# Decoder layer: normed rows made in one VectorE operation and transposed by DMA instead of by TensorE

## Chip, cores and metric

The kernel runs on the 8 cores of one Trainium2 chip, one sequence of the batch on each core, with no traffic between cores. The metric is the device time of the slowest core, in microseconds. Before the change it is 1769.07 us (median of 3 runs, 1768.05 to 1770.04).

## What is computed

One decoder layer on x of 8 x 4096 x 1024 float32. Each core does this for its 4096 tokens (cut from the reference):

```python
xn = rms_norm(x, mix_norm)                          # x * rsqrt(mean(x*x) + eps) * g
q, k, v, cb, cc, cx, ga, gc = split(xn @ w_in + b_in)
attn = sliding_window_attention(q, k, v, sinks)     # window 128
conv = cb * causal_depthwise_conv(cc * cx, conv_w)
merged = sigmoid(ga) * (attn @ w_attn_branch) + sigmoid(gc) * (conv @ w_conv_branch)
h = x + merged @ w_out
hn = rms_norm(h, ffn_norm)
gate, val = split(causal_depthwise_conv(hn @ w_up, ffn_conv_w))
h = h + (silu(gate) * val) @ w_down
out = rms_norm(h, final_norm)
```

## The kernel before

The 4096 tokens are 8 tiles of T = 512 tokens, each of 4 subtiles of 128 rows (`s` = 0 to 3). The weights do not all fit in SBUF as bf16, so the program has two passes: the mixer for all 8 tiles with the mixer's weights in `W`, then the FFN for all 8 tiles, whose weights overwrite `W` during the last mixer tile. Between the passes h goes through memory as float32 (`h`), and the normed h as bf16, already transposed (`hT`). The last tile is `L` = 7.

**Every engine's order is written out by hand**; each waits on semaphores counted by the producer. PSUM has 8 banks given out in turn: `psum_order` lists all uses, and TensorE's `bank_free` waits until the use 8 places back was read.

TensorE, per mixer tile: the projections of q, k (L356), v (L431); then four rounds `c` of `cx`, `cc`, `cb` (L356), scores (L368), probabilities times v and their sums (L390); then eight gate rounds of `ga`, `gc` (L356), attention branch (L449), conv branch (L454); then the output projection `wout` (L399, 64 matmuls, four subtiles), which needs the 8 sums in `mergedT` that POOL makes (L860) from what DVE gated (L732) with ACT's sigmoids (L603). `cc` of round 1 takes the bank that `cb` of round 0 held, so it waits for DVE's L718, the end of a chain ACT L546 (exp of scores), ACT L579, DVE L704, POOL L847, DVE L709, L712, L718. All tensors that matmuls read hold features on the partitions.

How rows become such a tensor: ACT squares a subtile (L505, `x_square`, `h_square`; the sum goes to `ss`), POOL's `root` takes the power -0.5 (L796, L804, into `rs`), ACT scales the rows into `xsb` as bf16 (L511, `x_scale`, `h_scale`), TensorE transposes them in 8 blocks into a PSUM bank (`rows_transpose`, L348), and DVE multiplies by the norm's weights, a value per partition, on the way to SBUF: into `nT` for x (`x_rows`, L663), into `hT` for h (`h_rows`, L672). There are 32 groups of 8 transposes for x and 32 for h. Those for x of the next tile stand between the subtiles of `wout`; those for h of a tile stand in the first four gate rounds of the next tile, or in the FFN's first tile for tile L. `nT` is single: x of the next tile may be written once `gc` of gate round 7 has been computed.

SP issues the plain DMAs in one order: x in (L932), h out (L938), hT out (L942), and in the FFN h in (L964), `hnT` in (`load_hn`, L952, 1 MB, into the place of `nT`), out (L970). POOL issues the weights, float32 in memory and cast to bf16 on the way: `load_up(j)` (L783, two items, 22 of them) and `load_down(n)` (L788). In tile L they follow as slots come free; `load_down(5)` to `(7)` come at step j = 11 of the FFN's first tile.

FFN, per tile: 22 steps `j` of two up projections (L483), ACT L633, DVE L755, ACT L620, POOL L898, then 176 down matmuls (L412), DVE L766 and L770. `load_hn(t + 1)` waits for the last up projection of tile t, so it has the down projection's time.

Of the kernel before, what the change touches and what calls it, by code (L numbers as in the profile page):

```python
# [13 lines left out]
T = 512  # L14
# [8 lines left out]
C_G1 = 34  # L23
C_G2 = 42
C_CW = 50
C_FW = 62
C_SK = 194
C_BV = 198
C_GF = 326
NCST = 1350  # L30
# [33 lines left out]
def psum_order(ntiles):  # L64

    order = [("nx", 0, s) for s in range(NSUB)]
    for t in range(ntiles):
# [13 lines left out]
        for c in range(8):  # L81
            order.extend([("ga", t, c), ("gc", t, c), ("ab", t, c), ("vb", t, c)])
            if t > 0 and c < 4:
                order.append(("hx", t - 1, c))
        for s in range(NSUB):
            if s == 3 and t + 1 < ntiles:
                order.append(("nx", t + 1, 3))
            order.extend([("wo", t, s, 0), ("wo", t, s, 1)])
            if s < 3 and t + 1 < ntiles:
                order.append(("nx", t + 1, s))  # L90
    for t in range(ntiles):
        for j in range(22):
            order.extend([("up", t, 2 * j), ("up", t, 2 * j + 1)])
            if t == 0 and j in (2, 4, 6, 8):
                order.append(("hx", ntiles - 1, (j - 2) // 2))
# [17 lines left out]
def build_nc(ntiles):  # L113
# [11 lines left out]
    hT_d = nc.dram_tensor("hT", [4 * ntiles, 128, 1024], BF16).ap()  # L125
# [3 lines left out]
    with ExitStack() as ctx:  # L129
# [17 lines left out]
        cst = sb("cst", [128, NCST], F32)  # L147
# [12 lines left out]
        tmp = [sb("tmp%d" % i, [128, 512], F32) for i in range(6)]  # L160
        X = sb("X", [128, 8, D], F32)
# [45 lines left out]
        xs_done = newsem("xs_done")  # L207
# [10 lines left out]
        nT_done = newsem("nT_done")  # L218
        hT_done = newsem("hT_done")
# [25 lines left out]
        cst_in = newsem("cst_in")  # L245
        cbf_in = newsem("cbf_in")
# [5 lines left out]
        hT_out = [newsem("hT_out%d" % i) for i in range(2)]  # L252
# [36 lines left out]
        def bank_free(pe, key):  # L289
# [45 lines left out]
        def tensor_program(pe):  # L335
# [5 lines left out]

            def rows_transpose(key, n):
                s = key[2]
                pe.wait_ge(xs_done, n)
                bank_free(pe, key)
                pbf = bank(key).bitcast(BF16)
                for kc in range(8):
                    ins = pe.transpose(pbf[:, kc * 128:(kc + 1) * 128], xsb[s][:, kc * 128:(kc + 1) * 128], ident)  # L348
                ins.then_inc(full(key)[0], 1)
# [67 lines left out]
            pe.wait_ge(cbf_in, 16)  # L417
            pe.wait_ge(set_done, 3)
            for s in range(NSUB):
                rows_transpose(("nx", 0, s), n_row("x", 0, s))  # L420
            for t in range(ntiles):
                pe.wait_ge(nT_done, 4 * t + 4)
# [18 lines left out]
                for c in range(8):  # L441
# [14 lines left out]
                    if t > 0 and c < 4:  # L456
                        rows_transpose(("hx", t - 1, c), n_row("h", t - 1, c))
# [9 lines left out]
                for s in range(1, NSUB):  # L467
                    if t < L:
                        rows_transpose(("nx", t + 1, s - 1), n_row("x", t + 1, s - 1))
                        if s == 3:  # L470
                            rows_transpose(("nx", t + 1, 3), n_row("x", t + 1, 3))
                    for hh in range(2):
                        wout(t, s, hh, range(8))
            for t in range(ntiles):
                pe.wait_ge(hn_in, 16 * (t + 1))
                for j in range(22):
                    for m in (2 * j, 2 * j + 1):
# [4 lines left out]
                        for kc in range(8):  # L482
                            ins = pe.matmul(bank(key), W[:, m, kc * 128:(kc + 1) * 128], hnT[:, :, kc, :], start=kc == 0, stop=kc == 7)  # L483
                        ins.then_inc(full(key)[0], 1)
                    if t == 0 and j in (2, 4, 6, 8):
                        s = (j - 2) // 2
# [640 lines left out]
```

## Time and profile before

| | |
|---|---|
| median of 3 runs | 1769.07 us (1768.05 to 1770.04) |
| the profiled execution's own time | 1768.53 us |
| its span, slowest core | 1767.0 us (cores 1761.8 to 1767.0) |
| granted TensorE clock, all cores | 0.991 to 0.995 of full |
| TensorE busy | 1695.2 us, 96% |
| VectorE, ScalarE, GpSimd busy | 942.1, 796.4, 595.6 us |
| mixer pass | to 845 us; tiles 1 to 6 take 101.2 to 103.1 us each |
| FFN pass | 845 us to the end |

The page gives shares over the whole span. The program is a sequence of stages, so the reading goes by stretches: where TensorE stood, and for whom. A matmul row's duration is its latency; from start to start of neighbouring rows one reads what it occupies.

### The profile page before, as it was taken

The numbers are of one execution on the slowest core, as the hardware profiler recorded it, in microseconds if no ns is written. First come the engines' busy times: TensorE is split into PE (matmuls) and PEld (weight loads), VectorE is DVE, ScalarE is ACT, GpSimd is POOL, SyncE is SP. The second block draws the span as 40 slices with busy tenths as digits, with TensorE's granted clock in tenths as the row PEclk, the third lists the DMA queues.
The fourth block names the chain that finished last, engine by engine and source line by source line (L and its number), as shares of the span: only waits on it lengthen the run. The fifth ranks groups of instructions, "written<-read, shape, count | busy, mean of one in ns | idle before, by whom it ended". The sixth has DMA issues, their size and how long they took to land.

```text
span 1767.0 us, 29092 instructions; the slowest of 8 cores (1761.8 to 1767.0 us)
## 1 busy us (share of the span) xinstructions
PE 1695.2 (96%) x8394; PEld 780.3 (44%) x8506; DVE 942.1 (53%) x1256; ACT 796.4 (45%) x1596; POOL 595.6 (34%) x964
## 2 busy tenths in 40 slices
PE   4999999999999999989999999999999999999998
PEld 2444444444444444434444444444444444444443
DVE  1535354453535445353773855738647476474672
ACT  3545454544546454452652534515435254253451
POOL 3323333222323223244341433414324244242341
PEclk9999999999999999999999999999999999999999
DMA  9941020202102020159951012011120120201201
GB/s 168 188 109 44 31 89 25 96 19 67 38 34 85 24 96 22 51 82 178 224 99 70 31 37 84 2 60 60 34 87 1 54 67 25 94 3 48 72 1 49
DMA packets 43323, 116.97 MB, mean 66 GB/s; under 512 B 3488, under 2 KB 3616, under 8 KB 43168
## 3 DMA queue, kind: packets, MB, share of 16 engines
q1 hardware_dynamic: 27552, 84.69, 14.2%
q0 software_dynamic: 15616, 30.41, 11.2%
q8 instruction: 74, 1.21, 0.3%
q14 instruction: 81, 0.66, 0.1%
HBM read 103.55 MB, written 41.94 MB: 82 GB/s over the span
## 4 chain that ended last, share of the span: by engine, by line
PE 83%; issue 5%; ACT 4%; DVE 3%; POOL 2%; DMA 2%; ACTq 0%; POOLq 0%; SPq 0%; DVEq 0%
PE ps L483 34%; PE ps L356 19%; PE ps L412 17%; PE ps L399 4%; ACT s_tmp L603 2%; PE ps L454 2%; PE ps L449 2%; PE ps L348 2%; PE ps L390 1%; DVE s_tmp L732 1%; DVE s_tmp L709 1%; DMA s_hnT<-hT 1%; DMA s_X<-x 1%; PE ps L368 1%; POOL s_rs L804 1%
## 5 line engine op out<-in xcount | busy, mean ns | idle before, releaser
L483 PE MATMUL ps<-s_hnT,s_W 128*128 128x512 bf16 x2816 | 609.7, 379 | 1.6 <-DMA s_hnT<-hT 1.6
L755 DVE SCALAR_TENSOR_TENSOR s_tmp<-ps,s_cst,s_tmp 128x511 f32<-128x511 f32 x704 | 478.5, 743 | 120.4 <-POOL s_tmp L906 102.1
L356 PE MATMUL ps<-s_nT,s_W 128*128 128x512 bf16 x2072 | 481.0, 385 | 26.7 <-DVE s_AC L718 20.5
L483 PEld LDWEIGHTS ps<-s_hnT,s_W 128*128 128x128 bf16 x2816 | 275.3, 98 | 333.1 <-issue 2.0
L633 ACT ACTIVATE s_tmp<-ps,s_cst 128x512 f32<-128x512 f32 x352 | 241.1, 687 | 224.7 <-PE ps L483 219.5
L356 PEld LDWEIGHTS ps<-s_nT,s_W 128*128 128x128 bf16 x2112 | 204.1, 99 | 281.8 <-issue 59.7
L898 POOL TENSOR_TENSOR s_actT<-s_tmp,s_tmp 128x512 bf16<-128x512 f32 x176 | 224.3, 1275 | 134.7 <-ACT s_tmp L620 130.7
L732 DVE TENSOR_TENSOR s_tmp<-ps,s_tmp 128x512 f32<-128x512 f32 x128 | 85.1, 689 | 223.9 <-ACT s_tmp L603 137.7
L860 POOL TENSOR_TENSOR s_mergedT<-s_tmp,s_tmp 128x512 bf16<-128x512 f32 x64 | 81.0, 1265 | 257.3 <-DVE s_tmp L732 253.7
L505 ACT ACTIVATE s_tmp<-s_X 128x1024 bf16<-128x1024 f32 x32 | 33.8, 1057 | 252.5 <-DVE s_X L766 252.5
L796 POOL TENSOR_SCALAR s_va<-s_ss 128x1 f32<-128x1 f32 x96 | 18.4, 192 | 369.8 <-ACT s_tmp L505 256.2
L603 ACT ACTIVATE s_tmp<-ps,s_cst 128x512 f32<-128x512 f32 x128 | 83.6, 681 | 99.4 <-PE ps L356 92.9
L906 POOL TENSOR_TENSOR s_tmp<-s_tmp,s_fx 128x2 f32<-128x2 f32 x308 | 60.2, 197 | 192.6 <-ACT s_tmp L633 191.1
L620 ACT ACTIVATE s_tmp<-s_tmp 128x512 f32<-128x512 f32 x176 | 110.6, 628 | 28.5 <-DVE s_tmp L755 28.5
L399 PE MATMUL ps<-s_W,s_mergedT 128*128 128x512 bf16 x503 | 114.8, 379 | 7.7 <-POOL s_mergedT L860 7.2
L766 DVE TENSOR_TENSOR s_X<-ps,s_X 128x512 f32<-128x512 f32 x64 | 43.9, 691 | 144.2 <-PE ps L412 143.2
L505 ACT ACTIVATE s_xsb<-s_X 128x1024 bf16<-128x1024 f32 x64 | 67.4, 1054 | 93.5 <-DVE s_X L682 85.7
L511 ACT ACTIVATE s_xsb<-s_X,s_rs 128x1024 bf16<-128x1024 f32 x64 | 72.0, 1140 | 79.7 <-POOL s_rs L804 79.7
L546 ACT ACTIVATE s_PT<-ps 128x512 bf16<-128x512 f32 x126 | 65.1, 602 | 86.8 <-PE ps L368 86.7
L813 POOL TENSOR_TENSOR s_PT<-s_PT,s_cbf 128x1024 bf16<-128x1024 bf16 x31 | 68.4, 2208 | 98.7 <-ACT s_PT L546 98.7
L412 PE MATMUL ps<-s_W,s_actT 128*128 128x512 bf16 x376 | 91.6, 379 | 0.4
L770 DVE SCALAR_TENSOR_TENSOR s_X<-s_X,s_rs,s_cst 128x1024 f32<-128x1024 f32 x32 | 41.1, 1285 | 87.3 <-POOL s_rs L804 87.3
(75 smaller groups left out, 1470.9 us busy)
## 6 DMA issues: line engine op xcount, KB each, us to landing
s_X<-x SPq DMA_DIRECT2D x32, 512.0 KB, 6.3
h<-s_X SPq DMA_DIRECT2D x32, 512.0 KB, 2.6
s_X<-h SPq DMA_DIRECT2D x32, 512.0 KB, 8.2
out<-s_X SPq DMA_DIRECT2D x32, 512.0 KB, 2.6
s_W<-wst POOLq DMA_DIRECT2D x24, 512.0 KB, 15.3
s_W<-wst POOLq DMA_DIRECT2D x12, 768.0 KB, 32.3
hT<-s_hT SPq DMA_DIRECT2D x32, 256.0 KB, 2.0
s_hnT<-hT SPq DMA_DIRECT2D x8, 1024.0 KB, 5.8
```

The source lines that it names most:

```text
L356: ins = pe.matmul(bank(key), ap[:, kc * 128:(kc + 1) * 128], nT[:, kc, :], start=kc == 0, stop=kc == 7)
L399: ins = pe.matmul(bank(key), mergedT[:, kc, s * 128:(s + 1) * 128], W[:, NI_MIX + kc, hh * 512:(hh + 1) * 512], start=kc == 0, stop=kc == 7)
L412: ins = pe.matmul(bank(key), actT[:, j, s * 128:(s + 1) * 128], ap[:, hh * 512:(hh + 1) * 512], start=j == 0, stop=j == 21)
L483: ins = pe.matmul(bank(key), W[:, m, kc * 128:(kc + 1) * 128], hnT[:, :, kc, :], start=kc == 0, stop=kc == 7)
L505: act.activation(out=junk, in_=src, func=AF.Square, scale=1.0 / 32.0, accum_out=ss[:, col:col + 1]).then_inc(sq_done, 1)
L603: act.activation(out=tmp[(2 * c + i) % 6][:], in_=bank(key), func=AF.Sigmoid, bias=cc(C_BIAS + ITEMS[18 + 3 * c + i][2]), scale=1.0).then_ ...
L620: act.activation(out=tmp[2 * j % 6][:], in_=tmp[2 * j % 6][:], func=AF.Silu).then_inc(silu_done, 1)
L633: act.activation(out=tmp[m % 6][:], in_=bank(key), func=AF.Identity, scale=cc(C_FW + m * 3 + 2)).then_inc(fa_done, 1)
L732: dve.tensor_tensor(out=x[:], in0=bank((kind, t, c)), in1=x[:], op=ALU.mult).then_inc(gm_done, 1)
L755: dve.scalar_tensor_tensor(out=a[:, lo:T], in0=bank(("up", t, m))[:, 0:T - lo], scalar=cc(C_FW + m * 3 + kk), in1=a[:, lo:T], op0=ALU.mult ...
L860: pool.tensor_tensor(out=mergedT[:, c, :], in0=tmp[2 * c % 6][:], in1=tmp[(2 * c + 1) % 6][:], op=ALU.add).then_inc(mg_done, 1)
L898: pool.tensor_tensor(out=actT[:, j, :], in0=tmp[2 * j % 6][:], in1=tmp[(2 * j + 1) % 6][:], op=ALU.mult).then_inc(act_done, 1)
```

## The change

The norm's weights become rows: `G1` (mix_norm, later final_norm) and `G2` (ffn_norm), float32, the same on all 128 partitions, each loaded by a DMA of 512 KB. `cst` shrinks from 1350 to 310 columns. DVE makes a normed subtile of bf16 rows in one operation, X times `rs` times `G1` or `G2`. ACT's L511 and TensorE's L348 with their PSUM banks are gone. x rows are transposed by SP's DMA from `xsb` to `nT` (SBUF to SBUF, 256 KB each). h rows are stored as rows (`hn`), and the load into `hnT` transposes (memory to SBUF, 1 MB).

```diff
             def x_rows(t, s):
-                key = ("nx", t, s)
-                dve.wait_ge(*full(key))
-                if t > 0:
-                    dve.wait_ge(*full(("gc", t - 1, 7)))
-                dve.tensor_tensor(out=nT[:, :, s * 128:(s + 1) * 128],
-                                  in0=bank(key).bitcast(BF16).rearrange("p (k t) -> p k t", k=8),
-                                  in1=cc(C_G1, 8).unsqueeze(2).to_broadcast([128, 8, 128]), op=ALU.mult).then_inc(nT_done, 1)
+                r = row_slot(t, s)
+                dve.wait_ge(rs_done, n_row("x", t, s))
+                dve.wait_ge(x_in[r], 16 * (t // 2 + 1))
+                if t == 1:
+                    dve.wait_ge(nT_in[s], 16)
+                elif t > 1:
+                    dve.wait_ge(hn_out[s], 16 * (t - 1))
+                dve.scalar_tensor_tensor(out=xsb[s][:], in0=X[:, r, :], scalar=rs[:, s:s + 1], in1=G1[:],
+                                         op0=ALU.mult, op1=ALU.mult).then_inc(xs_done, 1)
...
+                dve.wait_ge(rs_done, n_row("h", t, s))
+                dve.wait_ge(h_done, 8 * t + 2 * s + 2)
+                if t < L:
+                    dve.wait_ge(nT_in[s], 16 * (t + 2))
...
             for t in range(ntiles):
+                if t > 0:
+                    for s in range(NSUB):
+                        h_rows(t - 1, s)
                 dve.wait_ge(*full(("v", t)))
...
-                    if t > 0 and c < 4:
-                        h_rows(t - 1, c)
+                    if t < L and 3 <= c <= 6:
+                        x_rows(t + 1, c - 3)
                 for s in range(NSUB):
-                    if t < L and s > 0:
-                        x_rows(t + 1, s - 1)
-                        if s == 3:
-                            x_rows(t + 1, 3)
                     wout(t, s)
+                    if t == L and s > 0:
+                        h_rows(L, s - 1)
+            h_rows(L, 3)
...
-                        for j in {0: (7, 8, 9), 1: (10, 11), 2: (12,), 3: (13, 14), 4: (15,), 5: (16, 17), 6: (18,), 7: (19, 20)}[c]:
+                        for j in {0: (7, 8, 9), 1: (10, 11), 2: (12,), 3: (13, 14)}.get(c, ()):
                             load_up(j)
                 for s in range(NSUB):
                     root("h", t, s)
-            load_up(21)
+            pool.wait_ge(hn_in, 16)
+            for j in range(15, 22):
+                load_up(j)
...
+            def turn_x(t, s):
+
+                sp.wait_ge(xs_done, n_row("x", t, s))
+                if t > 0:
+                    sp.wait_ge(*full(("gc", t - 1, 7)))
+                sp.dma_start_transpose(out=nT[:, :, s * 128:(s + 1) * 128], in_=xsb[s][:]).then_inc(nT_in[s], 16)
+
+            def store_hn(t, s):
+                sp.wait_ge(xs_done, n_row("h", t, s))
+                r0 = t * T + s * 128
+                sp.dma_start(out=hn_d[r0:r0 + 128, :], in_=xsb[s][:]).then_inc(hn_out[s], 16)
...
-                for i in range(2):
-                    sp.wait_ge(hT_out[i], 16 * 2 * (t + 1))
-                sp.dma_start(out=hnT[:].rearrange("p s k t -> p s (k t)"),
-                             in_=hT_d[4 * t:4 * t + 4].rearrange("s p n -> p s n")).then_inc(hn_in, 16)
+                for s in range(NSUB):
+                    sp.wait_ge(hn_out[s], 16 * (t + 1))
+                sp.dma_start_transpose(out=hnT[:], in_=hn_d[t * T:(t + 1) * T, :]).then_inc(hn_in, 16)
```

TensorE now waits for the four `nT_in` before the projections of a tile. The squares' unneeded products go into `PT` instead of `xsb`. Order on the engines at the two places that matter:

TensorE, end of a mixer tile and start of the next (L399 and L380 are the output projection, L356 and L337 the projections), before:

```order
L454 MATMUL ps<-s_AC,s_W 128x512 x4
L399 MATMUL ps<-s_W,s_mergedT 128x512 x16
L348 MATMUL ps<-s_cbf,s_xsb_73 128x128 x8
L399 MATMUL ps<-s_W,s_mergedT 128x512 x16
L348 MATMUL ps<-s_cbf,s_xsb_74 128x128 x8
L399 MATMUL ps<-s_W,s_mergedT 128x512 x16
L348 MATMUL ps<-s_cbf,s_xsb_75 128x128 x8
L348 MATMUL ps<-s_cbf,s_xsb_76 128x128 x8
L399 MATMUL ps<-s_W,s_mergedT 128x512 x16
L356 MATMUL ps<-s_nT,s_W 128x512 x40
```

and now:

```order
L433 MATMUL ps<-s_AC,s_W 128x512 x4
L380 MATMUL ps<-s_W,s_mergedT 128x512 x64
L337 MATMUL ps<-s_nT,s_W 128x512 x40
L410 MATMUL ps<-s_W,s_nT 128x128 x32
L349 MATMUL ps<-s_QT,s_KT 128x512 x4
```

The 32 transposes are gone, and the 64 output matmuls stand in one piece between the gates and the next tile's projections.

VectorE at the same place (L682 and L636 add the output projection to x, L694 and L653 take v out of PSUM), before:

```order
L732 TENSOR_TENSOR s_tmp_59<-ps,s_tmp_59 128x512
L682 TENSOR_TENSOR s_X<-ps,s_X 128x512 x2
L663 TENSOR_TENSOR s_nT<-ps,s_cst 128x8x128
L682 TENSOR_TENSOR s_X<-ps,s_X 128x512 x2
L663 TENSOR_TENSOR s_nT<-ps,s_cst 128x8x128
L682 TENSOR_TENSOR s_X<-ps,s_X 128x512 x2
L663 TENSOR_TENSOR s_nT<-ps,s_cst 128x8x128 x2
L682 TENSOR_TENSOR s_X<-ps,s_X 128x512 x2
L694 TENSOR_TENSOR s_Vt<-ps,s_cst 128x512
L655 TENSOR_TENSOR s_PT_70<-s_PT_70,s_cbf 128x1024
L704 SCALAR_TENSOR_TENSOR s_CX_67<-ps,s_cst,s_tmp_56 128x512
```

and now, from gate round 6 on:

```order
L616 SCALAR_TENSOR_TENSOR s_xsb_77<-s_X,s_rs,s_G_62 128x1024
L691 TENSOR_TENSOR s_tmp_58<-ps,s_tmp_58 128x512
L691 TENSOR_TENSOR s_tmp_59<-ps,s_tmp_59 128x512
L636 TENSOR_TENSOR s_X<-ps,s_X 128x512 x8
L626 SCALAR_TENSOR_TENSOR s_xsb_74<-s_X,s_rs,s_G_78 128x1024
L626 SCALAR_TENSOR_TENSOR s_xsb_75<-s_X,s_rs,s_G_78 128x1024
L626 SCALAR_TENSOR_TENSOR s_xsb_76<-s_X,s_rs,s_G_78 128x1024
L626 SCALAR_TENSOR_TENSOR s_xsb_77<-s_X,s_rs,s_G_78 128x1024
L653 TENSOR_TENSOR s_Vt<-ps,s_cst 128x512
L605 TENSOR_TENSOR s_PT_71<-s_PT_71,s_cbf 128x1024
L663 SCALAR_TENSOR_TENSOR s_CX_68<-ps,s_cst,s_tmp_56 128x512
```

The next tile's x rows are made in gate rounds 3 to 6 instead of between the output additions, and the finished tile's h rows right before v instead of in the next gate rounds.

## Rows read from the trace of the kernel before

**Rows 1.** Page, parts 1 and 3: busy us (share); SP's queue: packets, MB, share

```profile
PE 1695.2 (96%) x8394; PEld 780.3 (44%) x8506; DVE 942.1 (53%) x1256; ACT 796.4 (45%) x1596; POOL 595.6 (34%) x964
...
q1 hardware_dynamic: 27552, 84.69, 14.2%
```

**Rows 2.** Waits, waiter <- releaser: us in total, times, longest us

```profile
PE ps L356 <- DVE s_AC L718: 20.5, 7, 3.6
...
PE ps L399 <- POOL s_mergedT L860: 7.2, 7, 1.3
...
PE ps L483 <- DMA s_hnT<-hT: 1.6, 1, 1.6
```

**Rows 3.** Timeline of PE, FFN's first tile: start us, us, instruction

```profile
855.41 0.61 PE L348 MATMUL ps<-s_cbf,s_xsb 128*128 128x128 bf16 x8
855.86 7.07 PE L483 MATMUL ps<-s_hnT,s_W 128*128 128x512 bf16 x32
862.77 0.61 PE L348 MATMUL ps<-s_cbf,s_xsb 128*128 128x128 bf16 x8
```

**Rows 4.** Timeline, end of mixer tile 1 (in brackets: idle before, releaser)

```profile
207.80 3.62 PE L356 MATMUL ps<-s_nT,s_W 128*128 128x512 bf16 x16
...
212.36 1.15 ACT L511 ACTIVATE s_xsb<-s_X,s_rs 128x1024 bf16<-128x1024 f32 x1 [3.35 <-POOL s_rs L804]
...
212.98 3.19 PE L399 MATMUL ps<-s_W,s_mergedT 128*128 128x512 bf16 x14
...
214.54 1.29 DVE L732 TENSOR_TENSOR s_tmp<-ps,s_tmp 128x512 f32<-128x512 f32 x2 [4.72 <-ACT s_tmp L603]
...
217.38 0.59 PE L399 MATMUL ps<-s_W,s_mergedT 128*128 128x512 bf16 x2 [1.21 <-POOL s_mergedT L860]
```

**Rows 5.** Timeline, start of mixer tile 2; and a table load of tile 1

```profile
239.49 2.17 ACT L511 ACTIVATE s_xsb<-s_X,s_rs 128x1024 bf16<-128x1024 f32 x2
240.47 0.90 PE L368 MATMUL ps<-s_QT,s_KT 64*128 64x512 bf16 x4
...
241.68 1.28 ACT L546 ACT_TABLE_LOAD   x1
...
248.56 2.13 POOL L813 TENSOR_TENSOR s_PT<-s_PT,s_cbf 128x1024 bf16<-128x1024 bf16 x1
248.64 2.59 DVE L709 SCALAR_TENSOR_TENSOR s_tmp<-s_CX,s_cst,s_tmp 128x512 f32<-128x512 f32 x1 [1.11 <-POOL s_tmp L847]
...
253.16 3.61 PE L356 MATMUL ps<-s_nT,s_W 128*128 128x512 bf16 x15 [2.83 <-DVE s_AC L718]
...
172.82 1.28 ACT L603 ACT_TABLE_LOAD   x1 [0.98 <-DVE s_AC L724]
```

**Rows 6.** Windows of PE after such a wait: us, busy, granted clock, DMA share, GB/s

```profile
354.60:357.60 3.00, 2.73 (x7) 0.50 0.02 5
```

**Rows 7.** Page, part 6: DMA issues, KB each, us to landing

```profile
hT<-s_hT SPq DMA_DIRECT2D x32, 256.0 KB, 2.0
s_hnT<-hT SPq DMA_DIRECT2D x8, 1024.0 KB, 5.8
```

**Rows 8.** Landing of load_hn(0), issued at 828.5 us beside weights, min/median/max

```profile
DMA to landing us min/median/max: 16.2/16.2/16.2
```

**Rows 9.** Windows of 5 us with the last ten down items on the DMA engines

```profile
890.00:895.00 5.00, 5.00 (x25) 1.00 0.16 16
895.00:900.00 5.00, 5.00 (x25) 1.00 1.08 172
...
910.00:915.00 5.00, 5.00 (x25) 1.00 0.15 28
```

**Rows 10.** Page, part 5: a VectorE operation of the new one's form

```profile
L770 DVE SCALAR_TENSOR_TENSOR s_X<-s_X,s_rs,s_cst 128x1024 f32<-128x1024 f32 x32 | 41.1, 1285 | 87.3 <-POOL s_rs L804 87.3
```

**Rows 11.** Timeline, start of the program

```profile
21.50 0.55 POOL L804 TENSOR_TENSOR s_rs<-s_va,s_mhalf 128x1 f32<-128x1 f32 x1
...
28.21 4.00 PE L356 MATMUL ps<-s_nT,s_W 128*128 128x512 bf16 x9 [1.90 <-DVE s_nT L663]
```

More of the change, by code:

```diff
@@ L22 @@
 C_BIAS = 0
[L23 to L30, printed above, removed]
+C_CW = 34
+C_FW = 46
+C_SK = 178
+C_BV = 182
+C_G1 = 310
+C_G2 = C_G1 + D
+C_GF = C_G2 + D
+NCST = C_GF + D
 def item_table():
@@ L64, in psum_order @@
 def psum_order(ntiles):
-    order = [("nx", 0, s) for s in range(NSUB)]
+    order = []
     for t in range(ntiles):
@@ L251, in build_nc @@
         h_out = [newsem("h_out%d" % i) for i in range(8)]
-        hT_out = [newsem("hT_out%d" % i) for i in range(2)]
+        nT_in = [newsem("nT_in%d" % i) for i in range(4)]
+        hn_out = [newsem("hn_out%d" % i) for i in range(4)]
         hn_in = newsem("hn_in")
@@ L340, in weights @@
                 return W[:, i, :]
[L342 to L349, printed above, removed]
             def project(t, it):
@@ L482, in tensor_program @@
                         for kc in range(8):
-                            ins = pe.matmul(bank(key), W[:, m, kc * 128:(kc + 1) * 128], hnT[:, :, kc, :], start=kc == 0, stop=kc == 7)
+                            ins = pe.matmul(bank(key), W[:, m, kc * 128:(kc + 1) * 128], hnT[:, kc, :], start=kc == 0, stop=kc == 7)
                         ins.then_inc(full(key)[0], 1)
-                    if t == 0 and j in (2, 4, 6, 8):
-                        s = (j - 2) // 2
-                        rows_transpose(("hx", L, s), n_row("h", L, s))
                 pe.wait_ge(act_done, 22 * t + 19)
@@ L552, in scalar_program @@
                 x_square(0, s)
-            for s in range(NSUB):
-                x_scale(0, s)
             act.wait_ge(sk_done, 1)
@@ L910, in gpsimd_program @@
                     if t == 0 and j == 11:
-                        pool.wait_ge(*full(("hx", L, 3)))
+                        for s in range(NSUB):
+                            pool.wait_ge(hn_out[s], 16 * ntiles)
                         load_down(5)
-                        for i in range(2):
-                            pool.wait_ge(hT_out[i], 16 * 2 * ntiles)
+                        pool.wait_ge(xs_done, n_row("h", L, 3))
                         load_down(6)
@@ L981, in sync_program @@
                         store_h(t - 1, s)
+                    for s in range(NSUB):
+                        store_hn(t - 1, s)
                 if t < L:
```

134 lines of the change are left out of this document (51 added, 83 removed).

## The prediction

> **What bounds the kernel now.** The page comes first: TensorE is busy for 96% of the span [rows 1], so time is won where it does less, or where one of its waits ends. The list of waits, read for PE alone, names three that last [rows 2]: seven of 2.8 to 3.6 us for L718 (one at each start of mixer tiles 1 to 7), seven of about 1 us for L860 (the sums, in the output projection), and one of 1.6 us for `hnT` before the FFN. The timeline of PE gives the transposes' price: the 32 matmuls behind a group of eight start 0.45 us after it, though the group's row says 0.61 (latency), and the next group starts 6.91 us later, 0.216 us a matmul [rows 3]. The timelines of a tile's end and start show who is late there [rows 4, 5]. The windows with granted clocks show what a wait costs afterwards [rows 6], and the DMA views what room the new transfers have [rows 7 to 9].
>
> **Part by part.** The sum is made against the profiled execution, 1768.53 us, which is 0.5 us under the median of 1769.07.
>
> *Transposes on TensorE.* 64 groups go. The four at the program's start belong to the start, below. The other 60 stand in an unbroken row of matmuls: 60 x 0.45 = **27.0 us**. TensorE is the bound there, so all of it counts.
>
> *The wait for the sums.* At the end of tile 1, ACT's last scaling waits 3.35 us for POOL's power and starts at 212.36; the two sigmoids of gate round 7 stand behind it, DVE's gating starts at 214.54 after waiting for them, and TensorE loses 1.21 us at 217.38 [rows 4]. Without the scaling ACT has only sigmoids and squares, whose input is there, so gating follows TensorE's own banks (the last at about 213.1, the start of L399 at 212.98 and its latency). The last sum would be there about 215.2, before 216.2, where the 14 matmuls end [rows 4]. The new VectorE work for this round, `x_rows(t+1, 3)`, falls in round 6 and costs 1.285 us, the time of L770, which has its form [rows 10]; a round lasts 24 x 0.216 = 5.2 us and holds two gatings (1.29 us together) beside it. All seven waits go: **7.2 us**.
>
> *The wait for L718.* At the start of tile 2 ACT does its two late scalings from 239.49 to 241.66, then loads its table for 1.28 us, then the exps [rows 5]. Without them it waits for the first scores, which TensorE starts at 240.47 (first bank about 240.9), and only then loads the table: another row of this trace has 0.98 us of idle ahead of a table load, so the load stands behind the wait [rows 5]. The exps start about 0.8 us earlier, not 2.2. Behind them L709 took 2.59 us, because POOL's mask (L813) started 0.08 us before it and held it up [rows 5]; 0.8 us earlier it gets in ahead, but then L712, which also reads two SBUF tensors, meets that mask. I take 1.0 us of each wait: 7 x 1.0 = **7 us**. The bounds are 0 (the collision only moves) and 20.5 (all of it goes). DVE's four h rows now stand ahead of v: 4 x 1.285 = 5.1 us from about the last output addition on, while v comes 40 + some matmuls, over 9 us, into the tile. Covered.
>
> *Clock.* After such a wait some tiles run at 0.50 of the full clock, the 1.2 GHz level, for a while: 3.0 us in one [rows 6], in which half the work is lost, 1.5 us. Shorter waits should spare some of these. I take **1.5 us** in all, between 0 and 7 x 1.5 = 10.
>
> *Transposing x by DMA.* SP may issue when `gc` of round 7 is done, 211.4 [rows 4]. Until the next tile's projections TensorE has 8 + 64 matmuls, 72 x 0.216 = **15.5 us**; in that time four DMAs of 256 KB must land. No row has a transposing DMA. The near rows: 256 KB out takes 2.0 us alone, 1 MB in takes 5.8 us [rows 7], and the same 1 MB took 16.2 us beside a full queue of weights [rows 8]. Between tiles 1 and 6 no weights flow, so I take the 5.8 us for the four together, 6 to 8 with the queue's issuing, and the work is hidden. The bounds: hidden, or 16.2 - 15.5 = 0.7 us on each of seven tiles (5 us), and the rival below for more. What speaks against that is in the first rival.
>
> *`hnT`.* Its load for t > 0 has the down projection to hide in, 176 x 0.216 = 38 us against 5.8. The first has 15.5 us, too; before, it took 16.2 beside the weights [rows 8] and cost 1.6 us [rows 2]. Seven weight loads now wait for it, so it should land in time: **1.6 us**.
>
> *Weights put off.* POOL issues `load_up(15)` to `(21)`, 14 items, only after the roots of h, some 3 us after the FFN's start. The last ten down items ran for about 16 us at a full DMA share [rows 9], 1.6 us an item. So 14 up and the first 12 down items take 42 us, SP's traffic (4 MB of h, hn and `G1`, at 0.142 x 1767 / 84.69 = 3.0 us per MB [rows 1]) 12 more, and the last ten items 16: done about 73 us into the FFN. The down projection begins after 44 x 8 x 0.216 = 76 us. Nothing, but thin; up to 6 us if the share is worse.
>
> *Start.* `G1` takes the room that `cst` gives back (0.5 MB). The last power is there at 22.05 [rows 11]; DVE makes the row in 1.3 us, and the transposing DMA takes 2 to 6 us beside weights: 25.4 to 29.4 against 28.21 [rows 11]. **0**, between -2.8 and +1.2.
>
> *No price.* ACT loses 64 x 1.1 us, covered elsewhere by its idle time; DVE's 64 operations of 1.2 us become 64 of 1.285; in the FFN's first step DVE is late by a row or two, and the banks give it over 10 us.
>
> Sum: 27.0 + 7.2 + 7 + 1.5 + 1.6 = 44.3 us. 1768.53 - 44.3 = 1724.2, with 0.5 for the median **1725 us**. About 0.2% (3.5 us) is what a measurement here tells from no change.
>
> **Rivals.**
>
> *A: the crossbar is slow, and the wait takes the place of the transposes.* The point from which it decides is 15.5 us for four transposing DMAs; every microsecond over it is lost seven times. The kernel breaks even at 44.3 / 7 = 6.3 us over it. If 256 KB takes what 1 MB of plain data takes, 5.8 us, four take 23.2: 7.7 over, and 1.5 for the clock after an idle of that length, 9.2 x 7 = 64 us, so 1725 + 64 = **1789 us**. For it: every block crosses partitions, and nothing in this trace does. Against: fourfold is much, beside any plain DMA that ran without a full queue. The Trainium skill (VectorE: DVE Perf Modes, The three transpose paths) gives 1309 ns for a 128x128 block by DMA and 390 ns on TensorE, and its rules name TensorE where PSUM will do; eight such blocks in a row would be an estimate, by that page, of 10.5 us for each 256 KB, 42 for a tile, and some 195 us more in all. No row here shows whether blocks overlap.
>
> *B: only the work goes, not the waits.* TensorE is faster, so the chains that made it wait are as late as before relative to it. Then L718's wait stays, the clock too, and half of the sums': 27.0 + 3.6 + 1.6 = 32.2, **1737 us**. For it: the collision with the mask. Against: ACT's part is really shorter.
>
> *C: L718's wait vanishes.* Nothing is blocked by the mask: 20.5 and about 3 of clock in place of 7 and 1.5, **1710 us**. Tile 0, which has no late scalings, shows no such wait, but it has no table load either.
>
> *D: the weights are late* for the down projection, 6 to 15 us once: **1731 to 1740 us**.
>
> **How the numbers follow.** The forecast has 0.48, B 0.14, C 0.13, D 0.08 and A 0.17: 0.04 of A with some 6 us over per tile, which ends within 0.2% of before, and 0.13 with more. So faster by over 0.2%: 0.83; within: 0.04; slower: 0.13. The range runs from just under C, 1708, to 1755, where B and D come together with the 5 us of a nearly hidden transpose; outside lie A's 0.17 and the chance of more gain than C.
>
> **What would show it.** Right: tiles 1 to 6 of 95 to 97 us, between 101.2 and 103.1 now; four transposing DMAs of a tile landed within 15 us of issue; no PE wait for `nT` or `hnT`; the wait for the sums gone from the list; that for L718 near 1.8 us each; DMA done before the first down matmul. Wrong: PE waiting for a DMA into `nT` seven times (A); waits of 2.8 us as before (B) or none (C); PE waiting for `WDx` or `WDr` (D).

## The result and the profile after

The changed kernel takes 1742.3 us (median of 4 runs, 1741.72 to 1742.87), against 1769.55 us for the kernel before in the same comparison: a ratio of 0.9847, with a 95% interval of 0.983 to 0.9864. That is 27 us faster; 44 were forecast, and the range held it. All times here are of executions in which no die ran at a lowered clock.

The page of the changed kernel, parts 1, 3 and 5:

```profile
span 1741.3 us, 28005 instructions; the slowest of 8 cores (1736.4 to 1741.3 us)
...
PE 1656.2 (95%) x7838; PEld 749.6 (43%) x7994; DVE 947.6 (54%) x1256; ACT 733.2 (42%) x1532; POOL 606.8 (35%) x964
...
DMA packets 106343, 126.33 MB, mean 73 GB/s; under 512 B 70224, under 2 KB 70480, under 8 KB 106192
```

TensorE's busy time fell by 39 us and ScalarE's by 63, against [rows 1], yet the span fell by only 25.7 (the two profiled executions, 1767.0 and 1741.3 us). The new thing is in the last row: 70,224 packets of under 512 B, where the page of before counts 3,488. The transposing DMAs move 16.8 MB in these.

Its waits of PE (waiter, releaser: us in total, times, longest):

```profile
PE ps L337 <- DMA s_nT<-s_xsb: 48.9, 1, 48.9
PE ps L337 <- DVE s_AC L677: 17.1, 7, 3.4
PE ps L337 <- issue: 3.2, 19, 0.2
```

L677 is the L718 of before. Beside [rows 2], the wait for the sums (7.2 us) and that for `hnT` (1.6) are gone, and the seven at a tile's start fell only from 20.5 to 17.1. At the top stands a wait of 48.9 us: the program's start, where before the first projection began at 28.21 [rows 11]. The chain that ended last says what it consists of (start, us, what):

```profile
4.00 20.07 DMA s_X<-x
27.88 20.81 DMA s_nT<-s_xsb
48.93 11.40 PE ps L337 x40
```

One DMA of 256 KB took 20.81 us. The timeline of the start shows what surrounds it:

```profile
17.95 2.48 DVE L616 SCALAR_TENSOR_TENSOR s_xsb<-s_X,s_rs,s_G 128x1024 bf16<-128x1024 f32 x2 [17.95 <-DMA s_G<-cst]
19.33 11.60 SPq L905 DMA_TRANSPOSE s_nT<-s_xsb  x4
...
24.15 1.06 ACT L475 ACTIVATE s_PT<-s_X 128x1024 bf16<-128x1024 f32 x1 [1.84 <-DMA s_X<-x]
...
25.80 0.55 POOL L762 TENSOR_TENSOR s_rs<-s_va,s_mhalf 128x1 f32<-128x1 f32 x1
26.47 9.31 POOL L736 DMA_DIRECT2D s_W<-wst  x12
26.52 1.28 DVE L616 SCALAR_TENSOR_TENSOR s_xsb<-s_X,s_rs,s_G 128x1024 bf16<-128x1024 f32 x1 [1.71 <-POOL s_rs L762]
```

The last power is there at 26.35 (25.80 + 0.55), 4.3 us later than before. POOL, which holds its weight loads back until x is in, issues the next twelve from 26.47 on, and the last of the four transposing DMAs is issued at 27.88, 1.4 us after the first of them. The first three landed in 3.7 to 7.2 us after the start of their issue, as all landings here are counted. In the window from 28.00 to 48.90 the DMA engines are at a share of 0.99 with 152 GB/s, and PE has nothing.

The stages add up:

| | before | after | difference |
|---|---|---|---|
| start to first projection | 28.21 | 48.93 | +20.7 |
| first projection to FFN | 816.85 | 772.00 | -44.9 |
| FFN to the end | 921.9 | 920.4 | -1.6 |

The middle is the forecast's subject. The end of tile 1 and the start of tile 2:

```profile
226.16 6.48 SPq L905 DMA_TRANSPOSE s_nT<-s_xsb  x4
...
227.64 13.98 PE L380 MATMUL ps<-s_W,s_mergedT 128*128 128x512 bf16 x63
...
241.45 8.80 PE L337 MATMUL ps<-s_nT,s_W 128*128 128x512 bf16 x39
...
252.49 1.28 ACT L509 ACT_TABLE_LOAD   x1 [1.40 <-PE ps L349]
...
259.45 0.75 DVE L668 SCALAR_TENSOR_TENSOR s_tmp<-s_CX,s_cst,s_tmp 128x512 f32<-128x512 f32 x1 [1.11 <-POOL s_tmp L805]
...
259.84 2.35 POOL L771 TENSOR_TENSOR s_PT<-s_PT,s_cbf 128x1024 bf16<-128x1024 bf16 x1 [0.43 <-ACT s_PT L509]
260.31 2.42 DVE L671 SCALAR_TENSOR_TENSOR s_tmp<-s_CX,s_cst,s_tmp 128x512 f32<-128x512 f32 x1
...
263.80 3.61 PE L337 MATMUL ps<-s_nT,s_W 128*128 128x512 bf16 x15 [2.31 <-DVE s_AC L677]
```

The output projection is one run without a wait for the sums. Its four transposing DMAs are issued from 226.16 to 232.64 and land 3.0 to 3.4 us after each issue begins (the last begins at 231.4), so all are there some 8.3 us after the first was issued, and TensorE needs them after 15.3. The table load stands behind the wait for the scores. And as forecast, L668 (the L709 of before) now gets in ahead of POOL's mask at 0.75 us, while L671 runs into it and takes 2.42.

### The profile page after: what moved, and what is told of

Its sections match the earlier page's. It is cut to its first block, busy times and chain, and to the rows that moved or that the text cites. A ratio compares the mean times of both kernels' runs of the same rounds, so it can differ in the third digit from the quotient of the medians.

```text
span 1741.3 us, 28005 instructions; the slowest of 8 cores (1736.4 to 1741.3 us)
## 1 busy us (share of the span) xinstructions
PE 1656.2 (95%) x7838; PEld 749.6 (43%) x7994; DVE 947.6 (54%) x1256; ACT 733.2 (42%) x1532; POOL 606.8 (35%) x964
## 2 busy tenths in 40 slices
DMA packets 106343, 126.33 MB, mean 73 GB/s; under 512 B 70224, under 2 KB 70480, under 8 KB 106192
## 4 chain that ended last, share of the span: by engine, by line
PE 92%; DMA 2%; DVE 2%; issue 2%; ACT 1%; POOL 0%; SPq 0%; DVEq 0%; POOLq 0%; ACTq 0%
PE ps L456 35%; PE ps L337 24%; PE ps L393 17%; PE ps L380 6%; PE ps L428 3%; PE ps L433 3%; PE ps L371 1%; DMA s_nT<-s_xsb 1%; DMA s_X<-x 1%; PE ps L349 1%; DVE s_tmp L671 1%; PE ps L410 1%; ACT s_PT L509 1%; DVE s_tmp L668 0%; DVE s_AC L677 0%
## 5 line engine op out<-in xcount | busy, mean ns | idle before, releaser
L337 PE MATMUL ps<-s_nT,s_W 128*128 128x512 bf16 x2073 | 475.8, 383 | 70.4 <-DMA s_nT<-s_xsb 48.9
L337 PEld LDWEIGHTS ps<-s_nT,s_W 128*128 128x128 bf16 x2112 | 204.5, 99 | 328.7 <-issue 97.4
L583 ACT ACTIVATE s_tmp<-ps,s_cst 128x512 f32<-128x512 f32 x352 | 241.2, 687 | 223.6 <-PE ps L456 216.6
L561 ACT ACTIVATE s_tmp<-ps,s_cst 128x512 f32<-128x512 f32 x128 | 87.2, 687 | 174.0 <-PE ps L337 173.9
L754 POOL TENSOR_SCALAR s_va<-s_ss 128x1 f32<-128x1 f32 x96 | 22.9, 238 | 366.8 <-ACT s_tmp L475 256.5
L570 ACT ACTIVATE s_tmp<-s_tmp 128x512 f32<-128x512 f32 x176 | 110.7, 629 | 28.5 <-DVE s_tmp L713 28.5
L475 ACT ACTIVATE s_PT<-s_X 128x1024 bf16<-128x1024 f32 x64 | 67.4, 1053 | 115.9 <-DVE s_X L636 100.6
L380 PE MATMUL ps<-s_W,s_mergedT 128*128 128x512 bf16 x504 | 111.4, 379 | 0.4
L616 DVE SCALAR_TENSOR_TENSOR s_xsb<-s_X,s_rs,s_G 128x1024 bf16<-128x1024 f32 x32 | 41.0, 1285 | 98.4 <-POOL s_rs L762 80.4
L728 DVE SCALAR_TENSOR_TENSOR s_X<-s_X,s_rs,s_G 128x1024 f32<-128x1024 f32 x32 | 41.1, 1285 | 87.1 <-POOL s_rs L762 87.1
```

Source lines behind the costliest of these rows:

```text
L337: ins = pe.matmul(bank(key), ap[:, kc * 128:(kc + 1) * 128], nT[:, kc, :], start=kc == 0, stop=kc == 7)
L380: ins = pe.matmul(bank(key), mergedT[:, kc, s * 128:(s + 1) * 128], W[:, NI_MIX + kc, hh * 512:(hh + 1) * 512], start=kc == 0, stop=kc == 7)
L475: act.activation(out=junk, in_=src, func=AF.Square, scale=1.0 / 32.0, accum_out=ss[:, col:col + 1]).then_inc(sq_done, 1)
L561: act.activation(out=tmp[(2 * c + i) % 6][:], in_=bank(key), func=AF.Sigmoid, bias=cc(C_BIAS + ITEMS[18 + 3 * c + i][2]), scale=1.0).then_ ...
L570: act.activation(out=tmp[2 * j % 6][:], in_=tmp[2 * j % 6][:], func=AF.Silu).then_inc(silu_done, 1)
L583: act.activation(out=tmp[m % 6][:], in_=bank(key), func=AF.Identity, scale=cc(C_FW + m * 3 + 2)).then_inc(fa_done, 1)
```

## The experiments

Theory Q, for the start: the transposing DMA is slow because it shares the DMA engines with the twelve weight loads; by itself it is fast everywhere. Rival: the first tile's transposes are slow for another reason. Theory M, for the wait at a tile's start: the mask's collision and the table load make it; rival: the chain would be late without them.

**e1_hold.** POOL's weight loads of tile 0 wait until x is transposed:

```diff
             for s in range(NSUB):
-                pool.wait_ge(x_in[s], 16)
+                pool.wait_ge(nT_in[s], 16)
             for n in range(4, len(MIX_LOADS)):
```

> POOL issues the twelve large mixer loads and the two of the output projection only after the four transposing DMAs of x of tile 0 have landed, not after x has. Theory Q (the last transposing DMA took 20.8 us from issue to landing because it shared the DMA engines with the weights' queue): it lands about 3.5 us after its issue, the first projection starts near 31.5 us in place of 48.9, and the time falls by 12 to 17 us to 1725 to 1730 us; what is lost of that is weights that arrive later for tile 0. Rival R (the first use of the crossbar, or a transposing DMA from SBUF to SBUF at this place, is slow in itself): the first projection stays near 48 us and the time does not fall.

Measured: 0.9765 of before (0.9747 to 0.9782), 1727.4 to 1728.5 us. Its waits of PE:

```profile
PE ps L337 <- DMA s_nT<-s_xsb: 30.3, 1, 30.3
PE ps L337 <- DVE s_AC L677: 17.1, 7, 3.4
PE ps L380 <- DMA s_W<-wres: 2.1, 1, 2.1
```

No transposing DMA of the start now takes over 7.8 us on any core, and the first projection begins at 30.31: 18.6 us come back, 2.1 of them lost again because the later weights make the output projection wait, and 14 are left in the time. Q holds.

**e2_undo_put_off.** Q has a second place, which the change itself had covered. Here the weight loads of the FFN go back to where they stood before the change, so that `hnT` is loaded beside them:

```diff
-                        for j in {0: (7, 8, 9), 1: (10, 11), 2: (12,), 3: (13, 14)}.get(c, ()):
+                        for j in {0: (7, 8, 9), 1: (10, 11), 2: (12,), 3: (13, 14), 4: (15,), 5: (16, 17), 6: (18,), 7: (19, 20)}[c]:
                             load_up(j)
...
-            pool.wait_ge(hn_in, 16)
-            for j in range(15, 22):
-                load_up(j)
+            load_up(21)
```

> The weight loads of the FFN stand where they stood before the change, and POOL waits for nothing before the last of them, so the transposing load of hnT for the first FFN tile (1 MB, from memory) runs beside a full queue of weights. Theory Q1 (a transposing DMA is cut into small packets and each queue gives up one packet in turn, so beside the weights it crawls): 1 MB has four times the packets of one x subtile, which took 20.8 us, so it lands some 60 to 80 us after its issue or when the weights run out, and the FFN starts 40 to 60 us late: 1780 to 1800 us. Rival Q2 (the bytes are shared evenly, as with the plain 1 MB load that took 16.2 us beside weights before the change): it lands 16 to 20 us after issue, the FFN starts 1 to 5 us later than now, 1743 to 1747 us.

Measured: 1.0036 (1.0025 to 1.0047), about 1772 to 1779 us, slower than before. Waits of PE, the row of SP's queue, and the landing of `hnT` (min/median/max over the eight tiles), on the slowest core:

```profile
PE ps L337 <- DMA s_nT<-s_xsb: 45.3, 1, 45.3
PE ps L456 <- DMA s_hnT<-hn: 35.4, 1, 35.4
...
797.64 33.27 SPq L918 DMA_TRANSPOSE s_hnT<-hn  x1
...
DMA to landing us min/median/max: 6.0/6.2/50.3
```

The same 1 MB takes 6.2 us alone and 50.3 beside weights; before, the untransposed MB took 16.2 [rows 8]. SP's queue was held by it for 33.27 us. The cores differ: four had it after 20.2 to 24.9 us, with spans of 1744.9 to 1749.9, and four after 41.0 to 50.3, with spans of 1763.2 to 1770.8. So the 60 to 80 us expected by packets were reached on no core, and the 16 to 20 us expected by bytes at most nearly. The four slow ones are those where this DMA was issued first, at 797.6 to 800.3 against 801.8 to 803.2 on the others; why that matters is open. What follows for the change: putting the weights off is not a detail of it. Without that the whole gain is gone.

**e3_mask_later.** Theory M. POOL's second mask of a tile waits until DVE has done L668 and L671 of the first round:

```diff
                     if c < 3:
+                        if c == 0:
+                            pool.wait_ge(cvt_done, 8 * t + 2)
                         mask_before(t, c + 1)
```

> POOL's mask of the second block of scores in each tile (the first after the first conv round) waits until VectorE's second conv operation of that round is done. Nothing else changes. Theory M (VectorE's L671, 2.42 us in place of 0.75, is held up because POOL's mask reads SBUF first): it takes 0.75 us, TensorE's wait for the end of that chain falls from 2.4 us a tile to 0.8, seven times, so 10 to 12 us less than the changed kernel, 1730 to 1732 us. Rival N (the operation waits for something else, or the mask, now 1 us later, makes probabilities times v late): the wait stays or moves, and the time is within 3 us of 1742.

Measured: 0.9747 (0.9726 to 0.9768), 1724.7 to 1724.8 us. The wait of PE, and all 32 of L671 (ns, min/median/max):

```profile
...
PE ps L337 <- DVE s_AC L677: 5.3, 7, 1.5
...
L671 DVE SCALAR_TENSOR_TENSOR s_tmp<-s_CX,s_cst,s_tmp x32: 750/751/753, 67.6 to 748.2; 128x512 f32<-128x512 f32 x32
```

No L671 is slow any more, and 11.8 us of wait went, as expected. The time is 5 us under the 1730 to 1732 that were expected, and that is about what the clock gave, as an estimate: the mean granted clock of the slowest core rose from 0.996 to 0.999, and 0.4% of 1741 us is 7.0, 0.1% of 1723 is 1.7.

**e4_table_early.** The other half of M. ACT exponentiates 128x4 values that nobody reads, after the last k and ahead of the wait for the scores, so that its table is loaded by then:

```diff
                                scale=1.0).then_inc(qk_done, 1)
+                if t > 0:
+                    act.activation(out=dm[:], in_=cc(C_SK, 4), func=AF.Exp)
                 scores(t, 0)
```

> ScalarE does one exp of 128 x 4 constants right after it has moved k out of PSUM, in tiles 1 to 7, so that the table of exp is loaded while the first scores are still being computed; the result is not used. Theory T (the table load stands behind the wait for the scores and is part of the chain that TensorE waits for): the exps of the scores start some 1.2 us earlier; VectorE's L663 is then bound by its own bank and gains 0.9 us, which takes L671 out of the mask's way, so the wait of 2.4 us a tile nearly goes: 12 to 17 us less than the changed kernel, 1725 to 1730 us. Rival U (only the 0.9 us arrive, the collision stays): 6 us less, 1736 us.

Measured: 0.9734 (0.9713 to 0.9755), about 1722 us. In its timeline at the same place (lines lie 1 to 3 further down):

```profile
246.01 1.28 ACT L532 ACT_TABLE_LOAD   x1
...
247.41 2.06 ACT L510 ACTIVATE s_PT<-ps 128x512 bf16<-128x512 f32 x4
...
254.26 0.75 DVE L674 SCALAR_TENSOR_TENSOR s_tmp<-s_CX,s_cst,s_tmp 128x512 f32<-128x512 f32 x1
254.74 2.26 POOL L774 TENSOR_TENSOR s_PT<-s_PT,s_cbf 128x1024 bf16<-128x1024 bf16 x1 [1.37 <-ACT s_PT L510]
```

The exps start when the scores are there, the chain is about 1.3 us earlier, and DVE's second operation (L674 here) starts 0.48 us before the mask and takes 0.75 us; one wait of 2.1 us is left of seven. The gain, 20 us, is more than the 12 to 17 expected. So most of the wait can be had from either end, 11.8 us by the mask and 15.0 by the table: the collision needs the table load's delay.

**e5_hold_table.** e1 and e4 together.

> The edits of e1 and e4 together. They act at different places (the start of the program; the start of tiles 1 to 7), so their gains should add: 14.5 and 20 us from the changed kernel's 1742, so 1707 to 1710 us. If they share something, it is less, and the wait for the output projection's weights in tile 0 (2.1 us in e1) will show it.

Measured: 0.9666 (0.965 to 0.9681), about 1709 us (1707.6 to 1711.4). The waits of PE that are left:

```profile
PE ps L338 <- DMA s_nT<-s_xsb: 30.3, 1, 30.3
PE ps L381 <- DMA s_W<-wres: 3.9, 1, 3.9
...
PE ps L338 <- DVE s_AC L680: 2.1, 1, 2.1
```

The gains add. No other kernel of the study is faster: 33 us under the changed one and 60 under before.

**e6_act_back.** Theory S: ACT's scalings, not TensorE's transposes, made the waits, so with dummy scalings on ACT the waits return while the transposes stay gone. Rival: the waits became shorter because the transposes went, and stay as they are. ACT gets four scalings of a G row (as x's, in rounds 3 to 6) and two (as h's late ones, before the scores) in each of seven tiles, 42 in all (the expectation's count is too high), written where nobody reads:

```diff
                         x_square(t + 1, c - 2)
+                    if t < L and 3 <= c <= 6:
+                        spare("x", t + 1, c - 3)
...
                                scale=1.0).then_inc(qk_done, 1)
+                if t > 0:
+                    spare("h", t - 1, 2)
+                    spare("h", t - 1, 3)
+                    act.wait_ge(dm_done, dm[0])
                 scores(t, 0)
```

> The changed kernel with ScalarE's 56 scalings of tiles 1 to 7 put back at their old places (four in gate rounds 3 to 6, two after k), each waiting for the same power and taking the same time, but reading a constant and writing where the squares' unneeded products go. Nothing waits for them. Theory S (the two waits became shorter because ScalarE lost this work): the wait for the sums comes back with about 1 us a tile, 7 us, and that for the end of the first conv round rises from 2.4 to about 2.9 us a tile, so 1750 to 1753 us. Rival V (the waits became shorter through the transposes' absence on TensorE): the waits stay as they are, 1742 to 1744 us.

Measured: 1.0006 (0.9995 to 1.0017), about 1770 us: 28 us more than the changed kernel, and as long as before. Its waits of PE, and where the FFN begins:

```profile
PE ps L338 <- DMA s_nT<-s_xsb: 47.8, 1, 47.8
PE ps L338 <- DVE s_AC L696: 20.5, 7, 3.6
PE ps L381 <- POOL s_mergedT L837: 12.7, 7, 2.1
PE ps L372 <- ACT s_PT L522: 4.0, 6, 0.7
...
848.28 1.89 PE L457 MATMUL ps<-s_hnT,s_W 128*128 128x512 bf16 x8
```

The wait at a tile's start is to the digit that of before [rows 2]. The wait for the sums is not: 12.7 against 7.2. In gate rounds 3 to 6 of tile 1 ACT's scalings start 5.75 us apart (5.66 before), each waiting for a power that POOL makes behind the last sum, while TensorE's rounds start 5.18 apart; before, TensorE had a group of transposes more in round 3 as well. So ACT falls behind by some 0.6 us in each of these rounds, where it was 0.5 before. Against the changed kernel: 3.4 + 12.7 + 4.0 us of waits and 7 of clock (0.992 against 0.996), 27 of the 27.1 by which the spans differ. So S is right in its direction and its size was too small by a factor of three (28 us against 8 to 11).

That the total is that of before is no proof that the transposes were worth nothing. This kernel also pays for the start of the changed one, 47.8 us against 28.21, and that has nothing to do with ACT. From the first projection to the FFN it takes 800.5 us, against 816.85 before and 772.00 in the changed kernel. So of the 44.9 us that this stretch gained, 16.4 stay with 42 of ACT's 64 scalings put back, and 28.5 needed ACT's part: by the mechanism of rival B of the prediction, and more than the 12.1 us that B took off.

**e7_hold_more.** e5, and only two weight loads ahead of the hold in place of four, for the 4.3 us by which x is late:

```diff
-            for n in range(4):
+            for n in range(2):
                 load_mixer(n)
...
-            for n in range(4, len(MIX_LOADS)):
+            for n in range(2, len(MIX_LOADS)):
                 load_mixer(n)
```

> As e5, and POOL issues only the first two mixer loads (two items of 256 KB as bf16) before x of tile 0 is transposed, all others after. Theory Q: x arrives sooner (by about 9 us in place of 22) and the transposing DMAs run beside nothing, so the first projection starts near 20 us in place of 30. The weights then arrive at about 1.65 us an item while TensorE uses one in 1.73 us, so they just keep ahead: 1698 to 1703 us. Rival W (the weights' arrival is the bound of tile 0, and what the start wins is lost in waits for weights): no faster than e5.

Measured: 0.9683 (0.9669 to 0.9696), about 1712 us, 3 us slower than e5. Waits of PE:

```profile
PE ps L338 <- DMA s_nT<-s_xsb: 26.4, 1, 26.4
PE ps L338 <- DMA s_W<-wst: 4.9, 3, 3.4
PE ps L381 <- DMA s_W<-wres: 4.3, 1, 4.3
```

The last x is squared from 17.96 us on in place of 23.32, so x shares the DMA engines with the weights, too. But the 4 us won are given back to the same weights, which come later: tile 0 is bounded by them. The DMA engines are at a share of 0.70, 0.75 and 0.53 in the three windows of 5 us from 15 to 30, against 1.05, 1.10 and 0.86 in e5: holding more back leaves them partly idle, and the weights pay for it. The 1698 to 1703 us expected were not reached.

**e8_double_turn.** How far is the hidden transpose from being exposed (rival A)? Each transposing DMA of x in tiles 1 to 7 is issued twice, the first time into `QT`, which is free then:

```diff
+                        if g == 0:
+                            for s in range(NSUB):
+                                act.wait_ge(dt_in[s], 16 * t)
...
                 if t > 0:
                     sp.wait_ge(*full(("gc", t - 1, 7)))
+                    if s >= 2:
+                        sp.wait_ge(dt_in[s - 2], 16 * t)
+                    sp.dma_start_transpose(out=QT[:, 2 * (s % 2):2 * (s % 2) + 2, :].rearrange("p a (b c) -> p (a b) c", c=128), in_=xsb[s][:]).then_inc(dt_in[s], 16)
                 sp.dma_start_transpose(out=nT[:, :, s * 128:(s + 1) * 128], in_=xsb[s][:]).then_inc(nT_in[s], 16)
```

> In tiles 1 to 7 every transposing DMA of x is issued twice, the first copy into the place of q, which nothing reads then; so 8 in place of 4 lie between the last gate and the next tile's projections. SP issues one in 1.62 us and the last lands 3.3 us after its issue, so four end 9 us after the gate and eight 16 us after it, where TensorE has 15.3 us of matmuls. Theory (the transposes of x are hidden with 6 us to spare, and the point from which they cost is where the prediction put it): TensorE waits 1 to 3 us at each of seven tiles, 1749 to 1765 us. Rival (they overlap, or something else bounds them): no wait, 1742 us; or far more than 3 us a tile if the rate falls when more are queued.

Measured: 0.9848 (0.9834 to 0.9862), 1741.2 to 1741.6 us: no cost, where 1749 to 1765 us were expected. The first and the last of eight, and the next projections:

```profile
225.49 1.51 SPq L911 DMA_TRANSPOSE s_QT<-s_xsb  x1
...
235.38 1.30 SPq L912 DMA_TRANSPOSE s_nT<-s_xsb  x1
...
240.38 4.91 PE L338 MATMUL ps<-s_nT,s_W 128*128 128x512 bf16 x22
```

Eight are issued in 11.2 us, 1.4 each, and each lands within 3.4 us of its issue's start. The last lands 3.1 us after its issue began, 13.0 us after the first was issued, inside the 14.9 to the projections. Twice the work still fits, with 1.9 us to spare, so rival A was at least a factor of two away.

**e9_g2_late.** e5, with `G2` loaded after tile 0 instead of during it, if it is this DMA that makes the weights late by 3.9 us:

```diff
-            dve.wait_ge(g2_in, 16)
             for t in range(ntiles):
+                if t == 1:
+                    dve.wait_ge(g2_in, 16)
...
-            sp.dma_start(out=G2[:], in_=cst_d[:, C_G2:C_G2 + D]).then_inc(g2_in, 16)
...
+                if t == 0:
+                    sp.dma_start(out=G2[:], in_=cst_d[:, C_G2:C_G2 + D]).then_inc(g2_in, 16)
```

> As e5, and the 512 KB of G2 are loaded after the first tile instead of at the start, where they stand in the DMA engines' way while the last mixer weights are late (3.9 us in e5, after which the clock is at 0.50 for about 5 us). Theory: those weights come 1.5 to 2 us earlier, the wait falls to about 2 us and the slow stretch is shorter: 1704 to 1707 us against 1708.5 of e5. Rival: the wait is set by the weights' own queue, or G2 now comes late for the h rows of tile 0: no change, or slower.

Measured: 0.9665 (0.9652 to 0.9678), 1709.1 to 1711.3 us, the same as e5; the wait is 0.7 to 4.0 us by core, against 0.5 to 3.9. On most cores it is shorter (the median of the eight is 1.4 us, against 2.5 in e5), but the slowest core sets the time, and there it is the same. So the 1704 to 1707 us expected were not reached.

**e10_three.** Why is a transposing DMA slow beside weights: its transposing, or its small packets? At the slow place of the changed kernel the same 256 KB are sent three times, one after the other: as 128 rows of 2 KB, untransposed in pieces of 256 B, and transposing:

```diff
+                if s == 3:
+                    sp.wait_ge(xs_done, n_row("x", 0, 3))
+                    sp.dma_start(out=mergedT[:, 0:2, :].rearrange("p a b -> p (a b)"), in_=xsb[3][:]).then_inc(pl_in, 16)
+                    sp.wait_ge(pl_in, 16)
+                    sp.dma_start(out=mergedT[:, :, 0:128], in_=xsb[3][:].rearrange("p (a b) -> p a b", a=8)).then_inc(pl_in, 16)
+                    sp.wait_ge(pl_in, 32)
                 turn_x(0, s)
```

> The changed kernel, and ahead of the last transposing DMA of tile 0, SP sends the same 256 KB twice more, one after the other, each waited for, into a place that nothing reads: first as rows of 2 KB, then as pieces of 256 bytes without a transpose, then the transposing DMA itself. All three run beside the weights' queue. Theory P (what is slow beside the weights is the number of packets, 1024 of 256 bytes where rows of 2 KB make 128): the first lands in 3 to 6 us, the second and the third in about 20 us each. Rival X (the crossbar is what suffers): the first two land in 3 to 8 us, the third in about 20. The program as a whole is some 25 to 45 us longer than 1742 us, for TensorE waits for all three.

Measured in a single execution (1770.6 us, longer for three in a row, as expected). By line on the slowest core: issue, and landing, of the rows of 2 KB, the 256 B pieces, and the transposing DMAs (whose maximum is this one):

```profile
L950 SPq DMA_DIRECT2D s_mergedT<-s_xsb x1: 554/554/554, 27.0 to 27.0; - x1
...
DMA to landing us min/median/max: 9.9/9.9/9.9
...
L952 SPq DMA_DIRECT2D s_mergedT<-s_xsb x1: 651/651/651, 36.9 to 36.9; - x1
...
DMA to landing us min/median/max: 19.9/19.9/19.9
...
L906 SPq DMA_TRANSPOSE s_nT<-s_xsb x32: 1216/1240/4636, 18.2 to 739.2; - x32
...
DMA to landing us min/median/max: 3.1/3.3/19.8
```

On all eight cores: 8.2 to 10.6, 18.9 to 19.9, and 18.9 to 19.8 us. The first ran while the engines' queues were filling (a share of 0.87, 141 GB/s), the others at 1.08 and 1.07 (169 and 175 GB/s); but it stood where the transposing DMA of the changed kernel stood, which took 20.8. The plain pieces are as slow as the transposing DMA, so it is not the transposing. What they share is the small packets: the changed kernel has 66,700 more small packets than the kernel before, for 16.8 MB of transposing DMAs, 251 B each, so 256 KB is about 1,040 packets, on 16 engines 65 each.

The price is not proportional to the packets either. Theory P expected 3 to 6 us for the rows of 2 KB, and they took 8 to 11: eight times the packets of the same bytes took twice the time. Worked out from these times, as an estimate, each of an engine's eight rows of 2 KB took 1.0 to 1.3 us, and each of its 65 small packets 0.3. So a DMA of many small packets is the slower one beside a full queue, but no run shows how the engines share their turns.

## Why the prediction came out as it did

The forecast's direction is there, and so is its mechanism between the start and the FFN: 1742.3 us against 1725. **The step that missed is the start**, put at 0 between -2.8 and +1.2, and measured at +20.7: the whole of the miss, since the rest gave -46.4 us where -44.3 were forecast. That the range held the time all the same is luck: its upper part was there for B, D and a nearly hidden transpose, and none of them came.

- *Start.* "The transposing DMA takes 2 to 6 us beside weights." It took 20.8 (19.1 to 21.0 on all cores). The rows read were right, but all of them were of plain DMAs: [rows 8] had 1 MB beside weights at 16.2 us, not quite three times its 5.8 alone, and three times the 2.0 of a plain 256 KB gives the 6 us of the upper bound. Beside the weights of the start even rows of 2 KB took 8 to 11 us, and small packets 19 to 21 (e10, changed kernel). That POOL issues twelve weight loads the moment x is in, right before the last transposing DMA, could be read in the order of the code. The second piece is 4.3 us on x: "`G1` takes the room that `cst` gives back" held in bytes, but x came later all the same. What `G1`'s place between the x loads has to do with it was not tried; e7 shows only that x's time hangs on what shares the engines: two weight loads fewer bring it 5.4 us forward. e1 gives back 18.6 us by order alone.
- *Transposes on TensorE.* 27.0 us is not measured by itself. The stretch from the first projection to the FFN gave 44.9 us; less the waits (7.2, 3.4 and the 1.6 for `hnT`) and the clock (about 7, below) it leaves 25.7 for the 56 groups that stood there, by the forecast 56 x 0.45 = 25.2. The other four stood in the FFN's first tile, where 1.6 us went.
- *The wait for the sums.* 7.2 us, right. e6 shows the reason: with ACT's scalings back, this wait is back, at 12.7 us.
- *The wait for L718.* 7 us of gain forecast, 3.4 measured; 2.4 us of each wait is left, not 1.8. What was forecast of the inside is seen: the table load behind the wait, one operation past the mask, the next one in it. The collision costs the same 1.7 us in its new place (2.42 against 0.75), as 1.84 in the old (2.59 against 0.75), and what is won is little more than the rest. e3 and e4 show that the wait's other 12 to 15 us could be had, by a small step of either engine: rival C's size, which the change alone does not bring.
- *Clock.* 1.5 us forecast, about 7 measured, as an estimate: mean 0.992 to 0.996 on the slowest core is 14.1 to 7.0 us of the span (by the medians of the dies, 0.993 and 0.994 before and 0.996 after, it is 4 to 5). That makes up for the step above, by luck.
- *`hnT`.* 1.6 us, right, because the weights are put off; e2 shows the price of leaving them, a wait of 5.3 to 35.4 us by core.
- *Weights put off.* Forecast to be done 73 us into the FFN, needed at 76. The last, `WDr`, was issued at 866.89 and landed 28.0 us later, at 894.9, so 74 into the FFN; the first down matmul came at about 897. The windows of 5 us show the queue running dry in time:

```profile
885.00:890.00 5.00, 4.95 (x24) 1.00 1.06 165
890.00:895.00 5.00, 5.00 (x25) 1.00 0.78 147
895.00:900.00 5.00, 4.95 (x24) 1.00 0.24 49
```

- *Transposing x, and rival A.* Hidden, with four DMAs in 8.3 us where 6 to 8 were forecast; A fell by a factor of two or more (e8). The Trainium skill's 1309 ns for a 128x128 block by DMA (VectorE: DVE Perf Modes, The three transpose paths) would have made, as an estimate, 10.5 us of each 256 KB; the trace has 3.3 us alone and 1.4 us for each of eight in a row, which is 0.18 us a block, so blocks overlap, and the measurement decides. *B* did not come about, but e6 shows its mechanism. *C* needed one more step (e3, e4), and *D* did not come about.
- *What would show it*: tiles 1 to 6 took 95.8 to 97.05 us, against 95 to 97 announced; the sums' wait and that for `hnT` are gone; the last weights were there before the down matmuls. "No PE wait for `nT`" did not hold: there is one, at the start, and the signs of an error named only seven of them.

## What to carry to other kernels

Before a transfer is moved or made anew, read what fills the DMA engines at that very moment, and look at its packets as well as its bytes: the same 256 KB is 3.3 us in one place and 20.8 in another. Work taken off the bounding engine pays in full only if the chains behind it get shorter too: here 16.4 of 44.9 us came without that. What stands ahead of such a chain can be something small that can be moved ahead of a wait, like the loading of a table here. A wait that a change puts in, like that of the weights for `hnT` here, may carry the whole gain.

## What the runs showed of the hardware

- Beside a full queue of weights, a small-packet DMA of 256 KB took 19 to 21 us, transposing or not, against 8 to 11 in rows of 2 KB; alone, the transposing one took 3.3 (e10). Transposing 1 MB from memory: 6.2 alone, 20 to 50 beside weights (e2).
- A transposing DMA holds SP's queue: 1.24 us for 256 KB, and 18 to 33 us for 1 MB when the engines are full (e2), so what is queued behind it waits.
- VectorE's L671, which reads two SBUF tensors, took 2.42 us while GpSimd's mask ran and 0.75 when it did not: with the mask put behind it (e3), or with the table load ahead of its wait, so that the operation starts before the mask (e4).
